# Sample queries turned on TensorE, forget sums in a shorter chain, and the last keys of pair 1 and query 1 ahead of the first scores

### What does this kernel compute?

```python
h = rmsnorm(x, p['mix_pre_g'])
qa, ka, va, logf, qb, kb, vb, ga, gb = in_projection(h, p['w_in'], p['b_f'])
o_a = fox_prompt(qa, ka, va, logf)          # forgetting attention, 8 heads of 64
...                                         # dilated attention, 3 groups of 4 heads
# fox_prompt, per block of 128 queries:
c_t = jnp.cumsum(logf, axis=1).transpose(0, 2, 1)
s = jnp.einsum('bqhd,bkhd->bhqk', q_i, k).astype(jnp.float32)
s = s + (c_i[..., :, None] - c_t[:, :, None, :])
s = jnp.where(k_pos[None, :] <= q_pos[:, None], s, NEG_INF)
p = jax.nn.softmax(s, axis=-1)
return jnp.einsum('bhqk,bkhd->bqhd', p.astype(v.dtype), v)
```

### Which lines change?

It does four things. The ten tiles of sample queries are transposed on TensorE into two rows, copied by ScalarE to a tile `qn`, and written by one transfer, where two transfers wrote them element by element. The selectors of pairs 0 and 1 are made before the forget logits' second half; the Ln follows the Exp directly on ScalarE, the copy of the mask row goes behind it, and the sums run ahead of the split of query 0. The second half of the keys of pair 1 and query 1 with its split move from behind the scores of head 0 to ahead of them. The scores of head 0 no longer wait for all banks and the forget sums at their start: their products of queries and keys come first, and the product that adds the sums comes last; the wait for all banks moves to the first turn.

```diff
-    s += ahead(("forget", 1)) + ahead(("query", 0)) + pair("mix_row", 2) + [("forget", 1), ("forget_sum", 0)]
+    s += [("pair_sels",)] + ahead(("forget", 1)) + ahead(("query", 0)) + pair("mix_row", 2) + [("forget", 1), ("forget_sum", 0)]
...
-    s += [("query", 0), ("query_split", 0), ("forget_sum", 1), ("forget_sum", 2), ka(0)[1]] + va(0)[4:5]
-    s += [("forget_sum", 3)] + va(0)[5:]
+    s += [("query", 0), ("forget_sum", 1), ("query_split", 0), ("forget_sum", 2), ("forget_sum", 3), ka(0)[1], ("forget_sum", 4)]
+    s += va(0)[4:] + ka(1)[1:] + [("query", 1), ("query_split", 1)]
...
-    s += [("scores", 0)] + ka(1)[1:] + [("recip", "a", 0), ("query", 1), ("query_split", 1)]
+    s += [("scores", 0), ("recip", "a", 0)]
...
+        s += take[0]
         if h == NHA - 2:
-            s += [("sample_queries",)]
-        s += take[0]
+            take = take[:1] + [part + [("query_rows", n)] * (n < len(QN_TILES)) for n, part in enumerate(take[1:])]
...
+    bank.update({("key", "a", 1, 0, 1): 5, ("query", 1): 0})
...
         def pe_scores_a(pe, hd):
-            pe.wait_ge(sel_done, hd // 2 + 1)
-            pe.wait_ge(nc_done, 1)
-            pe.wait_ge(nc_hi, 2)
             pe.wait_ge(q_done, hd // 2 + 1)
-            pe.wait_ge(key_lo, NTH["key", "a", hd // 2, 0, 1] + 1)
             if hd == 0:
-                for who, count in WIDE_EMPTIED.items():
-                    pe.wait_ge(emptied[who], count)
+                pe.wait_ge(key_lo, NTH["key", "a", 0, 0, 0] + 1)
+                pe.wait_ge(emptied["dve"], PRODUCTS["query", 0].empty)
+                pe_piece(pe, "a", 0, 0)
             else:
                 pe.wait_ge(ex_done, hd)
-            pe_piece(pe, "a", hd, 0)
-            pe_piece(pe, "a", hd, 1).then_inc(sc_done, 1)
+            pe.wait_ge(key_lo, NTH["key", "a", hd // 2, 0, 1] + 1)
+            pe.wait_ge(sel_done, hd // 2 + 1)
+            if hd == 0:
+                pe_piece(pe, "a", 0, 1)
+                pe.wait_ge(nc_done, 1)
+                pe.wait_ge(nc_hi, 2)
+                piece_sum(pe, "a", 0, 0)
+                piece_sum(pe, "a", 0, 1).then_inc(sc_done, 1)
+            else:
+                pe_piece(pe, "a", hd, 0)
+                piece_sum(pe, "a", hd, 0)
+                pe_piece(pe, "a", hd, 1)
+                piece_sum(pe, "a", hd, 1).then_inc(sc_done, 1)
...
             pe.wait_ge(pn_done, normed_upto(kind, hd, mix_tiles(kind, part)))
+            if n == 0:
+                for who, count in WIDE_EMPTIED.items():
+                    pe.wait_ge(emptied[who], count)
...
-        def act_sample_queries(act):
-            act.wait_ge(q_hi_done, PAIRS_A + 6)
-            for b in range(NB):
-                act.dma_start(q_rows[b].rearrange("(t p) -> p t", p=P), q_s[:, :, b], allow_slow_non_contiguous=True
-                              ).then_inc(qn_out, 16)
+        def pe_query_rows(pe, step):
+
+            pe_ready(pe, step)
+            t0, t1 = QN_TILES[step[1]]
+            pe.wait_ge(q_hi_done, PAIRS_A + 6)
+            for t in range(t0, t1):
+                last = pe.transpose(bank_of(step, P, P * (t - t0))[0:NB, :], q_s[:, t, :], ident[:, :])
+            last.then_inc(mm_done, 1)
+
+        def act_query_rows(act, step):
+            t0, t1 = QN_TILES[step[1]]
+            src = product(act, step, P * (t1 - t0))
+            act.activation(qn[:, t0 * P:t1 * P], src[0:NB, :], ACT.Copy).then_inc(emptied["act"], 1)
+            if step[1] == len(QN_TILES) - 1:
+                act.wait_ge(emptied["act"], PRODUCTS[step].empty)
+                act.dma_start(q_rows, qn[:, :]).then_inc(qn_out, 16)
...
                 elif kind == "forget_sum":
                     if step[1] == 0:
-                        for p in range(2):
-                            act_pair_sel(act, p)
-
                         act.wait_ge(az_done, 1)
                         act.activation(lf_e[:, :], lf_a[:, :], ACT.Exp, scale=-1.0).then_inc(ez_done, 1)
-
+                        act.wait_ge(ez_done, 1)
+                        act.activation(lf_a[:, :], lf_e[:, :], ACT.Ln, bias=one_c[0:NHA, 0:1]).then_inc(l1_done, 1)
+                    elif step[1] == 1:
                         act.wait_ge(S("ncum_zero"), 1)
                         act.wait_ge(mask_in, 32)
                         act.activation(ncum[64:65, :], neg_mask[64:65, :], ACT.Copy).then_inc(nc_hi, 1)
```

More of the change, by code:

```diff
@@ L76 @@
 PT_PARTS = 4
+QN_TILES = ((0, 4), (4, 8), (8, 10))
 COPIES = 16 + 8 - 1
@@ L311, in chunks_of @@
     return []
-EMPTIED_BY = dict(bias="act", pre_sum="act", post_sum="act", post_row="act", mix_sum="act", mix_row="act", own_products="act",
+EMPTIED_BY = dict(bias="act", pre_sum="act", post_sum="act", post_row="act", mix_sum="act", mix_row="act", own_products="act", query_rows="act",
                   gate1="dve", up1="dve", win="dve", down1="dve", forget="dve", key="dve",
@@ L622, in build @@
         bias_spare = spare("bias_spare", [P, 2, 320], F32)
+        qn = Place(spare.at - 4 * (SPAN[2] + 2 * 320), spare.at)("q_new_rows", [NB, WA + WB], F32)
         qk_new = spare("qk_new", [P, 10, NB], F32)
@@ L1432, in piece_no, with piece_sum @@
             return len(DCHUNKS) * hd + n
+        def piece_sum(pe, kind, hd, n):
+            c0, w, _, bank, _ = score_pieces(kind)[n]
+            sel = pair_sel[:, (hd // 2) % 2, hd % 2, :] if kind == "a" else mask_sel[:, :]
+            return pe.matmul(ps[:, bank, 0:w], sel, ncum[:, c0:c0 + w], start=False, stop=True)
         def pe_piece(pe, kind, hd, n):
@@ L1445, in pe_piece @@
                 pe.matmul(out[:, w - P:w], ident_b[:, :], causal_b[:, :], start=False, stop=False, skip_group_check=True)
-            sel = pair_sel[:, (hd // 2) % 2, hh, :] if kind == "a" else mask_sel[:, :]
-            return pe.matmul(out, sel, ncum[:, c0:c0 + w], start=False, stop=True)
         def pe_scores_a(pe, hd):
-            pe.wait_ge(sel_done, hd // 2 + 1)
-            pe.wait_ge(nc_done, 1)
-            pe.wait_ge(nc_hi, 2)
             pe.wait_ge(q_done, hd // 2 + 1)
-            pe.wait_ge(key_lo, NTH["key", "a", hd // 2, 0, 1] + 1)
             if hd == 0:
-                for who, count in WIDE_EMPTIED.items():
-                    pe.wait_ge(emptied[who], count)
+                pe.wait_ge(key_lo, NTH["key", "a", 0, 0, 0] + 1)
+                pe.wait_ge(emptied["dve"], PRODUCTS["query", 0].empty)
+                pe_piece(pe, "a", 0, 0)
             else:
                 pe.wait_ge(ex_done, hd)
-            pe_piece(pe, "a", hd, 0)
-            pe_piece(pe, "a", hd, 1).then_inc(sc_done, 1)
+            pe.wait_ge(key_lo, NTH["key", "a", hd // 2, 0, 1] + 1)
[11 more added lines that the diff above has]
+                piece_sum(pe, "a", hd, 1).then_inc(sc_done, 1)
         def pe_scores_b(pe, hd, n):
@@ L1471, in pe_scores_b @@
                 pe.wait_ge(sc_read, before[-1] + 1)
-            pe_piece(pe, "b", hd, n).then_inc(pieces, 1)
+            pe_piece(pe, "b", hd, n)
+            piece_sum(pe, "b", hd, n).then_inc(pieces, 1)
         def dve_scores_a(dve, hd):
@@ L1488, in dve_scores_b @@
             _, w, _, bank, at = score_pieces("b")[n]
+            if hd == 0 and at + w > DOFF[2]:
+                dve.wait_ge(qn_out, 16)
             dve.wait_ge(pieces, piece_no(hd, n) + 1)
@@ L1635, in pool_bias @@
                     pool.wait_ge(out, ALL_BIAS_OUT)
+            if hd == 1:
+                pool.wait_ge(qn_out, 16)
             if hd == 3:
@@ L1754, in act_own_products @@
             act.activation(s_own[:, :], src[0:NB, :], ACT.Copy).then_inc(emptied["act"], 1)
-        def act_sample_queries(act):
-            act.wait_ge(q_hi_done, PAIRS_A + 6)
-            for b in range(NB):
-                act.dma_start(q_rows[b].rearrange("(t p) -> p t", p=P), q_s[:, :, b], allow_slow_non_contiguous=True
-                              ).then_inc(qn_out, 16)
+        def pe_query_rows(pe, step):
[12 more added lines that the diff above has]
+                act.dma_start(q_rows, qn[:, :]).then_inc(qn_out, 16)
         def act_sample_tokens(act):
             wait_rows_free(act)
-            act.wait_ge(qn_out, 16 * NB)
+            act.wait_ge(qn_out, 16)
             for b in range(NB):
@@ L2022, in _ @@
             pool.wait_ge(lf_out, 32)
-            pool.wait_ge(qn_out, 16 * NB)
+            pool.wait_ge(qn_out, 16)
             for kept in x_kept + [k_new_out]:
@@ L2104, in _ @@
                     act.activation(z, z, ACT.Identity, bias=bf_c[:, 0:1]).then_inc(lf_z_done, 1)
+                elif kind == "pair_sels":
+                    for p in range(2):
+                        act_pair_sel(act, p)
                 elif kind == "forget_sum":
                     if step[1] == 0:
-                        for p in range(2):
-                            act_pair_sel(act, p)
                         act.wait_ge(az_done, 1)
                         act.activation(lf_e[:, :], lf_a[:, :], ACT.Exp, scale=-1.0).then_inc(ez_done, 1)
```

(14 more changed lines are left out.)

### What did one profiled run look like?

How to read it: one execution, slowest core, us unless ns; L and a number is a source line. 1 busy time by engine, 2 the same in 40 slices (tenths; PEclk the granted TensorE clock), 3 DMA queues, 4 the chain that set the end, 5 groups by cost and what they waited for, 6 DMA issues and landing times. The chain is left out here.

```text
span 1367.6 us, 17477 instructions; the slowest of 8 cores (1360.0 to 1367.6 us)
## 1 busy us (share of the span) xinstructions
PE 1245.9 (91%) x6564; PEld 1055.9 (77%) x6564; DVE 806.6 (59%) x1259; ACT 544.3 (40%) x999; POOL 277.2 (20%) x300
## 2 busy tenths in 40 slices
PE   2999989999999999999999997999978897869996
PEld 1777767787878787787778796678877786869996
DVE  5675564555556464655447886556434475667873
ACT  3625233232313132221236655444322344567773
POOL 4600114131313223221310001000013242301100
PEclk9999999999999999999999999789988987679998
DMA  6222100211212121201134242323235476547982
GB/s 211 69 92 67 57 31 32 74 54 52 82 60 68 47 67 46 79 32 62 62 125 153 63 92 74 99 80 101 49 50 160 112 200 190 153 146 227 290 260 57
DMA packets 45707, 137.55 MB, mean 101 GB/s; under 512 B 10399, under 2 KB 14184, under 8 KB 44504
## 3 DMA queue, kind: packets, MB, share of 16 engines
q1 hardware_dynamic: 32144, 113.27, 27.3%
q0 software_dynamic: 5472, 11.85, 3.3%
q10 hardware_dynamic: 8008, 11.31, 3.2%
HBM read 134.02 MB, written 5.91 MB: 102 GB/s over the span
## 5 line engine op out<-in xcount | busy, mean ns | idle before, releaser
L784 DVE TENSOR_TENSOR w_lo<-w_raw,w_hi 128x1024 fp32r<-128x1024 f32 (+2 forms) x247 | 263.7, 1081 | 130.3 <-ACT w_hi L776 128.2
L776 ACT ACTIVATE w_hi<-w_raw 128x1024 fp32r<-128x1024 f32 (+2 forms) x247 | 218.0, 901 | 119.8 <-PE ps L859 75.3
L857 PE MATMUL ps<-h,w_hi 128*128 128x512 f32 (+3 forms) x480 | 192.2, 400 | 16.3 <-DVE w_lo L784 9.4
L859 PE MATMUL ps<-h,w_lo 128*128 128x512 f32 (+3 forms) x480 | 189.4, 395 | 0.0
L858 PE MATMUL ps<-h,w_hi 128*128 128x512 f32 (+3 forms) x480 | 189.2, 394 | 0.0
L784 DVE TENSOR_TENSOR w_lo<-factor_sums,w_hi 128x512 fp32r<-128x512 f32 x72 | 49.8, 691 | 153.3 <-ACT w_hi L776 153.0
L857 PEld LDWEIGHTS ps<-h,w_hi 128*128 128x128 f32 x480 | 93.3, 194 | 40.7 <-DVE w_lo L784 13.1
L890 PE MATMUL ps<-block,w_hi 128*128 128x512 f32 x288 | 114.6, 398 | 8.9 <-DVE product_sums L1010 8.9
L2336 DVE TENSOR_TENSOR acc<-acc,ps 128x512 f32<-128x512 f32 x144 | 94.6, 684 | 42.6 <-PE ps L859 42.6
L776 ACT ACTIVATE w_hi<-factor_sums 128x512 fp32r<-128x512 f32 x72 | 44.3, 626 | 179.5 <-PE ps L859 95.8
L892 PE MATMUL ps<-block,w_lo 128*128 128x512 f32 x288 | 114.0, 396 | 0.0
(11 more groups left out here) (362 smaller groups left out, 2651.7 us busy)
## 6 DMA issues: line engine op xcount, KB each, us to landing
w_raw<-w_chunks SPq DMA_DIRECT2D x207, 512.0 KB, 4.7
x_again<-x_t ACTq DMA_DIRECT2D x4, 1024.0 KB, 8.2
x_quarter<-x_t ACTq DMA_DIRECT2D x3, 1024.0 KB, 15.8
w_raw<-w_chunks SPq DMA_DIRECT2D x8, 384.0 KB, 5.2
buf_b<-cache_b POOLq DMA_DIRECT2D x4, 512.0 KB, 3.8
h_scaled<-bias_rows POOLq DMA_DIRECT2D x14, 128.0 KB, 5.4
cache_rows<-cache_b ACTq DMA_DIRECT2D x4, 384.0 KB, 4.6
x_quarter<-x_t SPq DMA_DIRECT2D x1, 1024.0 KB, 15.4
```

Of the source, the lines that this page charges most:

```text
L776: last = act.activation(dst(hi_of), src, ACT.Copy)
L784: last = dve.tensor_tensor(dst(lo_of), src, dst(hi_of).bitcast(F32), ALU.subtract)
L857: pe.matmul(out, hi, r_hi, start=(first and n == 0), stop=False, skip_group_check=not (first and end))
L859: last = pe.matmul(out, lo, r_hi, start=False, stop=(end and n == tiles - 1), skip_group_check=not (first and end))
```

### What were the times without the change?

| | |
|---|---|
| Median of 3 runs | 1365.56 us |
| Profiled execution | 1369.38 us |
| Its span on the slowest core (cores: 1360.0 to 1367.6) | 1367.6 us |
| PE busy | 1245.9 us (91%) |
| PE weight load busy | 1055.9 us (77%) |
| DVE busy | 806.6 us (59%) |
| ACT busy | 544.3 us (40%) |
| POOL busy | 277.2 us (20%) |
| DMA packets (under 512 B) | 45707 (10399) |
| Bytes moved, mean rate | 137.55 MB, 101 GB/s |

### Did it help?

Run time stayed within half a per cent, down by 0.4%.

Measured in 20 executions of each kernel, in turns on one chip: 1364.86 us before, 1359.04 us after, ratio 0.996 (95% interval 0.9947 to 0.9973). That is 5.8 us less where 15.6 were forecast (6 and 9, with the sum of 1350.6 written as 1350), and 1359.04 lies above the forecast range.

What follows compares the result with a forecast made beforehand. The prediction took TensorE, busy for 91% of the span, as the limit, standing still in two stretches. It summed 1365.6 - 6 - 9 = 1350 us, range 1342 to 1357, with faster at 0.93.

Steps and rivals of the forecast that it cites:

- the reordered start of the scores: Start of the forgetting-attention scores: filling TensorE's 7.74 us wait and its slow clock, less an uncovered softmax, nets about 6 us.
- the sample queries: Stretch around 994.5: one transfer of two rows replaces 2,560 single elements, ending TensorE's stop; net gain about 9 us.
- 7.5 us of work that fills the wait: Before the first scores: 24 key products of pair 1 and query 1 (about 2 us) occupy TensorE while it waited.
- the 5 expected: Start of the scores: the forget sums should be done about 5 us earlier.
- The new wait: Before head 1's scores, which reuse head 0's banks: TensorE waits for maximum, exponential and hand-overs, about 3.5 us.
- The clock term: Start of the scores: about 4.5 us lost at half clock goes; perhaps 2.5 returns after the softmax wait.
- its way to no gain: Uncovered softmax costs a long half-clock stretch and the stop at 994.5 stays: about 1364 us; within 0.3% given 0.05.
- 11 us of stop and slow clock: Sample queries: 6.4 to 8.2 us idle on other cores plus 3 to 5 of slow clock, about 11 us.
- 2 for the transposes: Sample queries: the ten added transposes and three evictions cost about 2 us.
- The reason given: Sample queries: TensorE's 5.48 us stop on issue read as instruction fetch queued behind the small elements.
- the 2 GB/s between 980 and 990: Sample queries: the DMA engines' low rate while single elements were written, cited before the stop at 994.5.

### Why was the prediction wrong?

**The main cause.** The forecast gave 6 us to the reordered start of the scores and 9 to the sample queries, and the first half gave nothing: the keys and the query that were moved ahead of the first scores brought two waits of their own. TensorE had waited 7.1 us there (mean of the cores of one profiled execution); after the change it waited 3.2 us and 3.5 us, and the stretch around it, from the last product with the diagonals to the first turn of head 0, took 40.4 us against 40.3. With the last keys of pair 1 and query 1 put back behind the scores of head 0, and everything else of the change kept, that stretch took 31.7 us and the kernel went to 0.9855 of before (0.9829 to 0.9882).

**The step that failed: "7.5 us of work that fills the wait".** The forecast put the last keys of pair 1 and query 1 ahead of the first scores to fill the wait there. The work was there, but it could not start. The split of the moved keys' weights stood, on ScalarE and VectorE, behind the very sums that the scores had waited for: on the slowest core ScalarE idled 5.20 us for the sums, and VectorE split the weights only after them, at 852.93; TensorE started at 854.21. (In the kernel before, what ended last was VectorE's eviction of the values, which ran behind the sums in the same way.) With the split put ahead of the masked sum and TensorE's order unchanged, the wait before the keys went and the stretch took 36.9 us, 3.5 less than with the whole change; in the kernel's time this did not show (0.9938 of before, against 0.9941 for the whole change on that chip). The sums did come earlier, as forecast: 19.2 us after the last product with the diagonals against 23.1, which is 3.9 us of the 5 expected. I had counted the order on TensorE alone. The Trainium skill, page "PSUM — Partial Sum Buffer", section "Engine vs sequencer instructions", says that the queues of ScalarE and VectorE are strictly first in, first out; the trace agrees, with 5.20 us of standing still in front of work for which only the order of the list was missing.

**The new wait was foreseen, and its size was right.** The forecast said 3.5 us for the uncovered softmax of head 0; it measured 3.5 us on every core. It is part of the cause all the same: with the first wait gone it grew to 4.2 us, and the stretch was then 3.4 us shorter than before (36.9 against 40.3) where 6 were forecast.

**The clock term had the wrong size and sign.** The forecast let go about 4.5 us lost to the half clock and kept 2.5, a gain of 2. Half clock costs something only while TensorE works; the estimate here is half of that time, from the two levels of 1.2 and 2.4 GHz. In this stretch the mean core spent 11.8 us at half clock before and worked in 7.6 of them, an estimated loss of 3.8 us; after the change it was 10.2 us, with work in 8.9 of them, an estimated 4.5 us. The long wait had covered 4.2 us of slow clock, the two short ones only 1.3. So the clock took 0.7 us more and not 2 less, which eats up what the waits gave back (7.1 to 6.7 us), and the stretch came out where it was. With both waits gone, by putting the keys and the query back, it was 1.3 us at half clock. The forecast had named a long half-clock stretch behind the softmax as part of its way to no gain, and that part came true.

**The sample queries: right, at the forecast size.** The stretch from the last scores of head 7 to the first dilated scores went from 51.0 to 42.0 us, 9.0 as forecast. The turned queries alone, on the kernel before, gave the same 42.0 us and 0.9905 (0.9882 to 0.9929) of its time. The forecast had added 11 us of stop and slow clock and taken off 2 for the transposes; by the profile it was about 10 and 1 (TensorE idle 8.2 us before and 1.4 after, 6.3 us of work at half clock before and none after), so that both terms were 1 us too high and the exact match is in part luck. That the single elements cause the stop is shown: with them gone, the waits on issue fell from 6.7 to 9.5 us on the eight cores to 1.4. The reason given, instruction fetch queued behind them, is supported by the records and not shown. On cores 0, 2, 4 and 7 of the kernel before, packets of instructions of 8 and 16 KB took 12.0 to 17.0 us among 2,592 small packets, where with the turned queries they took 0.3 to 0.8 and 0.9 to 1.7 us; on core 7 a packet of 16 KB was under way from 994.0 to 1005.9, and TensorE stood from 994.8 (not 994.5, as the forecast has it) to 1000.3. On cores 1, 3, 5 and 6 those of 8 KB were slower too, 1.8 to 3.0 us, but those of 16 KB took 0.9 to 3.5, and TensorE stopped all the same, which such lengths do not explain. One piece of evidence was no evidence: the 2 GB/s between 980 and 990 are there without the small elements too (2 GB/s on the same core with the turned queries alone); what differs is the share of time that the transfer engines were busy, 0.26 before against 0.01. The Trainium skill, page "DMA: Bandwidth & Descriptors", section "Rules for kernel authors", says that a strided last dimension becomes one descriptor per element; the 2,588 packets that vanished from ScalarE's queue agree with it, against 2,560 elements.

**What is left.** 9.0 gained less 1.8 lost until the last score of head 7 (104.7 against 106.5 us from the first turn on) is 7 us, within the interval of 3.7 to 7.2 that the ratio gives. The loss of 1.8 goes with the clock: in that stretch TensorE worked 13.9 us at half clock against 9.6, which is about 2 us. Neither half of the change alone shows it (104.4 us with either, and 9.8 and 8.1 us of work at half clock), and why the two together do stays open. The 6.0 us by which the last stage, from the first dilated scores to the end, was shorter in the profiled execution (333.9 against 339.9) are not a gain that can be counted on: four variants gave 336.8 to 339.8, in no order that follows what they change there. They go with the clock too: 61.9 us of work at half clock against 71.5, and 1.9 us less idle time. Whether the reordered start costs the slowest core something (the ratio was 0.996 and 0.9941 with both halves, 0.9905 with the queries alone, not all on one chip) stays open.

### What carries over to other kernels?

Work that is moved ahead on the busy engine to fill a wait fills it only if its operands are ready: follow its inputs back through the other engines' orders, and ask whether they stand behind the very thing that is waited for. Where work lies between two dependent steps, it may already be hiding a latency; moving it opens that latency, and two short waits can cost as much clock as a long one. Count time at half clock only where the engine works: what a wait covers costs nothing. A write of single elements can be paid for by an engine that never waits for it: here two transfers of 5 KB cost TensorE 9 us together.

### What did the runs show of the hardware?

- A transfer that TensorE did not wait for stopped it: on core 7 of the kernel before, 2,560 single elements, issued at 980, and a stop on nothing but issue from 994.8, 5.48 us long; the longest such stop in the runs here was 7.3 us. Instruction packets of 8 KB took 1.8 to 15.6 us beside them on the eight cores, and 0.3 to 0.8 without.
- After the change the granted clock was 0.50 behind a wait of 3.60 us and 0.53 behind one of 3.49, both shorter than the 7.74 us of before, and on the cores where the first wait was 2.6 us it was followed by 3.4 us at half clock. With the last keys of pair 1 and query 1 put back, and waits of 1.0 us and less in the same stretch, it stayed at 1.00 on five of eight cores; the other three had 3.4 us at half clock. The Trainium skill, page "TensorE: Matmul & The Clock Gate", section "What's actually happening", says that half rate is the resting state and activity releases it. The trace agrees: on core 6 after the change the clock was 0.50 from 855 to 860, behind the wait of 3.60 us, and 1.00 from 860 to 865, when TensorE had worked without a gap.
